# Six weight splits given to GpSimd, and the indexer's head weights computed by rows, in a decoder layer

## The chip, the cores and the metric

The kernel runs on one core of a Trainium2 chip. The metric is device time in microseconds (us), the median of three executions. A measurement of this kernel can tell a difference of about 1% from none.

## What is computed

One decoder layer on 256 tokens of width 1024, in float32. With h = RMSNorm(x), one projection of h feeds two attention branches; their outputs are merged under sigmoid gates and projected; then come a cross attention to 256 memory tokens and a mixture of 32 experts (2 for each token), and a last RMSNorm.

```python
h = rms_norm(x, norm_mix[l])
z = h @ w_in[l]
...
q_idx = z[..., OFF_IQ:OFF_IK].reshape(Bn, T, IDX_HEADS, IDX_DIM)
k_idx = z[..., OFF_IK:OFF_IW]
w_idx = z[..., OFF_IW:OFF_GA] * idx_scale
...
ob = dsa_attention(qb, kb, vb, q_idx, k_idx, w_idx, bias_b).reshape(Bn, T, W_B) @ w_ob[l]
ga = jax.nn.sigmoid(z[..., OFF_GA:OFF_GB])
gb = jax.nn.sigmoid(z[..., OFF_GB:IN_COLS])
x = x + (ga * oa + gb * ob) @ w_out[l]
```

In the second branch an indexer scores all keys: relu(q_idx k_idx) weighted over 8 heads by w_idx; the best 64 keys are kept.

## The kernel before

**Split products.** For accuracy each weight matrix of the front part, and each activation, is split into a high part (rounded to the fp32r format of TensorE) and a low part (the rest). A product is three matmuls: high by high, high by low and low by high. ScalarE writes the high part of a weight (line 1026, signal split_high), another engine then writes the low part as weight minus high part, one tensor_tensor over 128x2048 or, for the oa and ob matrices, 128x1024 numbers (low_weights, line 405). Before the change VectorE makes all of them. SPLITS lists the names in order; two buffers alternate, so a part can be made once the product two places ahead in the list has been computed. TensorE waits for the low part of a product's weights before it starts that product (weights_split). POOL_LOW names the parts that GpSimd makes: it is empty before the change. Each side has a semaphore of its own (low_set), and every wait asks for the right one.

**The order of the front part.** It is written out by hand. TensorE turns x, then computes the products iq and ikw, index scores for 4 of the 8 heads, ckv, the other index scores, and the products aq, ak, av. Nine slots (n = 0 to 8) follow: in each it computes the products of SLOT_JOBS[n], turns the probabilities of head pair n-1 (line 736), makes the scores of pair n (lines 723, 724) and weighs the values of pair n-1 (lines 755 to 757). VectorE in a slot: evacuates the oa products by multiplying them into the gate (line 1384), makes the low parts due, copies probabilities (1363), makes logits (1340 to 1348), and, once ScalarE has made the exponentials (1100), scales them (1352, 1355). Then come the four ob products (line 626), with a loop on VectorE over i = 0 to 3: multiply product obi into the gate (1400), add to the other branch (1403), a low part, and the low part of the merged activations (1406); ScalarE makes the high part of these between the last two (1149). The out products (line 640) need these activations, and the cross attention and the router follow them.

**The head weights.** The product ikw holds the index key (32 columns, repeated four times) and the 8 head weights. Before, the latter are computed with the 128x8 weights as stationary operand and the 256 tokens as moving operand (24 matmuls, line 671), giving 8 rows of 256. VectorE scales them (1284) and copies the key (1285), TensorE turns them (689), and VectorE copies the turned ones (1293), which lets the weighting (1302) start.

**GpSimd** computes inverse norms (1578, 1580) and turns the two gate tensors from tanh to sigmoid, one tensor_scalar over 128x2048 for each (1596). It does so for ga in slot 4 and for gb when the last gb product is evacuated.

**The experts.** 96 blocks of 2 MB of weights stream through 11 slots of SBUF on the SyncE queue: the first 11 as slots come free in the front part, the others one for each block that TensorE has used up (chunk_used). The first of the 8 expert steps needs the routing of all tokens, the last thing of the front part.

Of the kernel before, what the change touches and what calls it, by code (L numbers as in the profile page):

```python
# [8 lines left out]
ALU = mybir.AluOpType  # L9
# [6 lines left out]
P = 128  # L16
T, D = 256, 1024
TT = T // P
KD = D // P
# [3 lines left out]
IDX_HEADS, IDX_DIM = 8, 32  # L23
# [47 lines left out]
def shape_constants():  # L71
# [14 lines left out]
    for m, n in enumerate(dist):  # L86
        if n < 0:
            continue
        if n >= exact:
# [27 lines left out]

SLOT_JOBS = [[], ["km", "vm"], ["ga0", "ga1"], ["ga2", "ga3"], ["bq0", "bq1"], ["gb0", "gb1"], ["gb2", "oa0"],
             ["gb3", "oa1"], ["oa2", "oa3"]]
POOL_LOW = ()  # L120
IKW = 4 * IDX_DIM + IDX_HEADS


# [31 lines left out]
def decoder_layer(nc, x, mem, rel_bias, final_norm, norm_mix, w_in, ckv_norm, w_uk, w_uv, w_oa, w_ob,  # L155
                  w_out, norm_x, mem_norm, wq_x, wk_x, wv_x, wo_x, norm_moe, w_group, b_group,
                  w_router, b_router, w1, w3, w2, consts, buckets, below, out):
    with ExitStack() as ctx:
# [3 lines left out]
        def sem(name):  # L162
            return ctx.enter_context(nc.semaphore(name))
# [19 lines left out]
        with ExitStack() as early:  # L183
            h_high, h_low = (early.enter_context(nc.sbuf_tensor(f"h_{p}", [P, KD, T], F32R)) for p in ("high", "low"))
# [8 lines left out]
        gb = sb("gb", [P, KD, T])  # L193
# [6 lines left out]
        ikT = sb("ikT", [P, T])  # L200
        iw = sb("iw", [P, TT, IDX_HEADS])
        memory_kv_data = sb("memory_kv_data", [P, D])
# [34 lines left out]
        bias_rows = probT[0:2 * HEADS, 0, 0, :]  # L237
        one_hot = probT[0:BUCKETS, 1, 0, :]
        below_sb = probT[0:2 * HEADS, 1, 1, :]
        iwT = memory_kv_data[0:IDX_HEADS, 0:T]  # L240
        ckvT = iqT
        qxT = iqT
        unpicked = score
# [19 lines left out]
        ident = const[:, K_ID:K_ID + P]  # L263
# [60 lines left out]
        dve_step, pool_step = sem("dve_step"), sem("pool_step")  # L324
        sel_made, moved = sem("sel_made"), sem("moved")
        ikw_in = sem("ikw_in")
        iw_turned = sem("iw_turned")
        chunk_asked = sem("chunk_asked")

        def job(name):  # L330
# [9 lines left out]
        def job_evacuated(eng, name):  # L340
            b, n = job(name)
            eng.wait_ge(proj_free[b], n)

        def evacuates(ins, name):
            ins.then_inc(proj_free[job(name)[0]], 1)
# [55 lines left out]
        def low_weights(eng, name):  # L401

            eng.wait_ge(split_high, SPLITS.index(name) + 1)
            for (src, low), (_, high) in zip(pieces(name, w_low), pieces(name, w_high)):
                m = eng.tensor_tensor(low, src, high.bitcast(F32), ALU.subtract)  # L405
            m.then_inc(low_set[low_parts(name)[0]], 1)
# [147 lines left out]
        def _(pe):  # L554
# [18 lines left out]
            h = (h_high, h_low)  # L573
# [92 lines left out]
            for k in range(KD):  # L666
                for j, (w, x_) in enumerate(((wh, h_high), (wh, h_low), (wl, h_high))):
                    pe.matmul(o[:, 0:T], w[:, k, 0:P], x_[:, k, :], start=(k + j == 0), stop=(k == KD - 1 and j == 2))
            for k in range(KD):
                for j, (w, x_) in enumerate(((wh, h_high), (wh, h_low), (wl, h_high))):  # L670
                    m = pe.matmul(o[0:IDX_HEADS, T:2 * T], w[:, k, P:IKW], x_[:, k, :],
                                  start=(k + j == 0), stop=(k == KD - 1 and j == 2))
            end(m, "ikw")

            def index_logits(b):
# [8 lines left out]
            job_evacuated(pe, "iq")  # L684
            job_evacuated(pe, "ikw")
            index_logits(0)
            pe.wait_ge(biasrow_set, 1)
            for t in range(TT):
                m = pe.transpose(ps[:, 7, IDX_HEADS * t:IDX_HEADS * t + IDX_HEADS], iwT[:, t * P:(t + 1) * P],
                                 ident[0:IDX_HEADS, 0:IDX_HEADS])  # L690
            m.then_inc(iw_turned, 1)
            split_rows("ckv", h)
            pe.wait_ge(relu_set, 1)
            index_logits(1)
# [534 lines left out]
        def _(dve):  # L1229
# [6 lines left out]
            def then(ins):  # L1236

                mark(ins)
                dve.wait_ge(dve_step, steps[0])
# [41 lines left out]
            square(mem_sb[:, 1, :], 1, junk[:, 4:8, :].rearrange("p a b -> p (a b)"))  # L1281
            after("iq")
            o = job_computed(dve, "ikw")
            dve.tensor_scalar(iwT, o[0:IDX_HEADS, T:2 * T], IDX_HEADS ** -0.5 * IDX_DIM ** -0.5, None, ALU.mult)
            evacuates(dve.tensor_copy(ikT[:], o[:, 0:T]), "ikw")
            after("ikw")
            dve.wait_ge(rstd_set[1], 2)
            dve.tensor_scalar(mem_sb[:, 1, :], mem_sb[:, 1, :], rstd[:, 1, 1:2], None, ALU.mult).then_inc(mem_scaled[1], 1)
            dve.wait_ge(gain_in, 16 * 2)

            dve.wait_ge(const_in, 16)
            dve.wait_ge(iw_turned, 1)
            then(dve.tensor_copy(iw[:], ps[:, 7, 0:TT * IDX_HEADS].rearrange("p (t h) -> p t h", t=TT)))
            for b in range(2):
                dve.wait_ge(relu_set, b + 1)
                for h in range(4):
# [274 lines left out]
        @block.gpsimd  # L1571
        def _(pool):
            steps = [0]

            def inverse_rms(n, t, width, signal):

                steps[0] += 1
                pool.tensor_scalar(var[:, n, t], ssq[:, n, t], 1.0 / width, EPS, ALU.mult, ALU.add).then_inc(pool_step, 1)
                pool.wait_ge(pool_step, steps[0])
                pool.tensor_tensor(rstd[:, n, t], var[:, n, t], half[:, t], ALU.pow).then_inc(signal, 1)  # L1580

            def of_d_model(n):
                for t in range(TT):
                    pool.wait_ge(squares[t], n + 1)
                    inverse_rms(n, slice(t, t + 1), D, rstd_set[t])

            pool.wait_ge(half_set, 1)
            of_d_model(0)
            of_d_model(1)
            pool.wait_ge(csq_done, 2)  # L1590
            inverse_rms(4, slice(0, 2), RANK, crstd_set)
            def finish_gates(buf, branch):

                for i in range(4):
                    job_evacuated(pool, f"{branch}{i}")
                pool.tensor_scalar(buf[:], buf[:], 0.5, 0.5, ALU.mult, ALU.add).then_inc(gates_set, 1)

            finish_gates(ga, "ga")
            finish_gates(gb, "gb")
            of_d_model(2)  # L1600
            of_d_model(3)
            for t in range(TT):
                pool.wait_ge(fsq, t + 1)
                inverse_rms(5, slice(t, t + 1), D, frstd_set)
# [20 lines left out]
```

## Time and profile before

| | |
|---|---|
| median of 3 runs | 722.2 us (718.12 to 722.28) |
| profiled execution | 722.28 us |
| its span in the profile | 720.5 us, so 1.8 us lie around it |
| busy: PE, PEld | 518.2 us (72%), 328.3 us (46%) |
| busy: DVE, ACT, POOL | 203.6 us (28%), 145.0 us (20%), 16.8 us (2%) |
| HBM read | 242.53 MB |

PE is TensorE's matmuls, PEld its weight loads, DVE VectorE, ACT ScalarE, POOL GpSimd, SPq the queue of DMAs on SyncE. Times in the rows are from the start of the span.

### The profile page before, as it was taken

What the parts mean: (1) busy time and instruction counts of PE and PEld (TensorE: products, weight loads), DVE (VectorE), ACT (ScalarE), POOL (GpSimd) and SP (SyncE); (2) the same over time, 40 slices, a digit from 0 to 9 for tenths busy, and PEclk for the clock granted to TensorE, in tenths of its full rate; (3) what the DMA queues carried; (4) which work ended last, traced back from release to release, by engine and by line L of the source; (5) the groups of instructions that cost most, each with busy time, mean ns of one, the idle gap of its engine ahead of it and who ended that gap; (6) DMA issues with size and microseconds to landing.
All of it is one profiled execution on the core that took longest, in us unless ns stands there. A gap on an engine that the chain in (4) does not pass through costs nothing.

```text
span 720.5 us, 8729 instructions
## 1 busy us (share of the span) xinstructions
PE 518.2 (72%) x3798; PEld 328.3 (46%) x3798; DVE 203.6 (28%) x369; ACT 145.0 (20%) x248; POOL 16.8 (2%) x28
## 2 busy tenths in 40 slices
PE   4889999999879799795574474584575448357484
PEld 3789998898779654241131141141123114113121
DVE  4678566276775523010010010010000001001002
ACT  6444456254433422100000000000000000000002
POOL 1200001001000100000000000000000000000001
PEclk9989999999999999898797796798779779679787
DMA  8897533633379597999999999999999999999991
GB/s 288 261 353 256 177 117 117 234 118 117 118 272 409 213 372 270 430 428 427 428 427 430 427 428 429 426 428 427 428 427 429 427 428 428 428 428 427 420 390 74
DMA packets 48217, 244.21 MB, mean 339 GB/s; under 512 B 9072, under 2 KB 18480, under 8 KB 37424
## 3 DMA queue, kind: packets, MB, share of 16 engines
q1 hardware_dynamic: 48176, 243.62, 83.7%
q8 instruction: 32, 0.52, 0.3%
q14 instruction: 9, 0.07, 0.0%
HBM read 242.53 MB, written 4.22 MB: 342 GB/s over the span
## 4 chain that ended last, share of the span: by engine, by line
PE 48%; DMA 42%; DVE 4%; ACT 3%; issue 1%; SPq 1%; POOL 0%; POOLq 0%; PEldq 0%; DVEq 0%; ACTq 0%
PE ps L626 15%; DMA slots_late<-in_w 12%; PE ps L899 10%; DMA slots_own<-in_w 8%; DMA attn_data<-in_w 8%; PE ps L640 6%; PE ps L904 5%; DMA slot_spare<-in_w 4%; DMA slot_last<-in_w 4%; DMA slot_mixed<-in_w 4%; PE ps L608 2%; PE ps L971 1%; PE ps L913 1%; PE ps L561 1%; PE ps L660 1%
## 5 line engine op out<-in xcount | busy, mean ns | idle before, releaser
L899 PE MATMUL ps<-slots_own,x_sb 128*32 128x512 f32 x256 | 97.8, 672 | 20.2 <-DMA attn_data<-in_w 12.4
L899 PE MATMUL ps<-slots_late,x_sb 128*32 128x512 f32 x336 | 81.6, 675 | 41.6 <-DMA slots_own<-in_w 15.9
L405 DVE TENSOR_TENSOR w_low<-slots_own,w_high 128x2048 fp32r<-128x2048 f32 (+1 forms) x33 | 68.0, 2061 | 53.8 <-ACT w_high L1026 53.8
L1536 DVE TENSOR_TENSOR bqT<-ps,bqT 128x512 f32<-128x512 f32 x8 | 5.5, 691 | 237.6 <-ACT bqT L1203 237.6
L899 PE MATMUL ps<-slot_last,x_sb 128*32 128x512 f32 x112 | 61.0, 707 | 10.7 <-DMA slot_spare<-in_w 10.7
L904 PE MATMUL ps<-slots_own,vb 128*32 128x512 f32 x160 | 55.6, 711 | 15.7 <-DMA attn_data<-in_w 7.9
L1200 ACT ACTIVATE vb<-ps 128x256 f32<-128x256 f32 x8 | 3.1, 383 | 311.0 <-PE ps L941 311.0
L626 PE MATMUL ps<-h_high,w_high 128*128 128x256 f32 x224 | 64.8, 289 | 0.0
L626 PE MATMUL ps<-h_low,w_high 128*128 128x256 f32 x224 | 63.7, 284 | 0.0
L626 PE MATMUL ps<-h_high,w_low 128*128 128x256 f32 x224 | 63.6, 284 | 0.0
L1026 ACT ACTIVATE w_high<-slots_own 128x2048 fp32r<-128x2048 f32 (+1 forms) x33 | 56.1, 1700 | 23.4 <-PE ps L640 14.9
L899 PEld LDWEIGHTS ps<-slots_late,x_sb 128*32 128x32 f32 x336 | 21.1, 122 | 79.7 <-issue 79.7
L904 PE MATMUL ps<-attn_data,vb 128*32 128x512 f32 x128 | 45.0, 723 | 16.6 <-DMA slots_late<-in_w 8.4
L899 PE MATMUL ps<-slot_mixed,x_sb 128*32 128x512 f32 x80 | 45.9, 739 | 10.9 <-DMA attn_data<-in_w 10.9
L899 PE MATMUL ps<-attn_data,x_sb 128*32 128x512 f32 x160 | 45.1, 668 | 3.2 <-DMA slots_late<-in_w 3.2
L899 PE MATMUL ps<-slot_spare,x_sb 128*32 128x512 f32 x80 | 38.6, 711 | 10.9 <-DMA slots_own<-in_w 10.9
L626 PEld LDWEIGHTS ps<-h_high,w_high 128*128 128x128 f32 x224 | 43.4, 194 | 1.1 <-issue 1.1
L626 PEld LDWEIGHTS ps<-h_low,w_high 128*128 128x128 f32 x224 | 43.4, 194 | 0.2 <-issue 0.2
L626 PEld LDWEIGHTS ps<-h_high,w_low 128*128 128x128 f32 x224 | 43.3, 193 | 0.0
L899 PEld LDWEIGHTS ps<-slots_own,x_sb 128*32 128x32 f32 x256 | 23.0, 122 | 39.2 <-issue 39.2
L904 PE MATMUL ps<-slot_spare,vb 128*32 128x512 f32 x64 | 35.5, 718 | 7.2 <-DMA slots_own<-in_w 7.2
L1542 DVE COPY x_sb<-ps 128x512 f32<-128x512 f32 x8 | 5.5, 691 | 117.0 <-PE ps L904 117.0
(245 smaller groups left out, 976.0 us busy)
## 6 DMA issues: line engine op xcount, KB each, us to landing
slots_late<-in_w SPq DMA_DIRECT2D x27, 2048.0 KB, 34.9
slots_own<-in_w SPq DMA_DIRECT2D x26, 2048.0 KB, 34.9
attn_data<-in_w SPq DMA_DIRECT2D x18, 2048.0 KB, 33.3
slot_spare<-in_w SPq DMA_DIRECT2D x9, 2048.0 KB, 34.8
slots_own<-in_w_in SPq DMA_DIRECT2D x8, 2048.0 KB, 9.0
slot_last<-in_w SPq DMA_DIRECT2D x8, 2048.0 KB, 36.8
slot_mixed<-in_w SPq DMA_DIRECT2D x8, 2048.0 KB, 32.3
slots_own<-in_w_out SPq DMA_DIRECT2D x2, 2048.0 KB, 7.8
```

Source lines behind the costliest of these rows:

```text
L405: m = eng.tensor_tensor(low, src, high.bitcast(F32), ALU.subtract)
L561: m = pe.transpose(turned[:, k, t * P:(t + 1) * P], src[:, t, k * P:(k + 1) * P], ident)
L608: m = pe.matmul(o[:, i * n:(i + 1) * n], src[:, k, t * P:(t + 1) * P], w[:, k, c0:c0 + n], start=(k == 0), stop=(k == kk - 1))
L626: m = pe.matmul(o[:, i * T:(i + 1) * T], w[:, k, c], x_[:, k, :], start=(k + j == 0), stop=(k == kk - 1 and j == 2))
L640: m = pe.matmul(o[:, t * 256:(t + 1) * 256], x_[:, k, t * P:(t + 1) * P], w[:, k, :], start=(k + j == 0), stop=(k == KD - 1 and j == 2))
L660: m = pe.matmul(o[:, i * T:(i + 1) * T], w[:, k, i * P:i * P + P], x_[:, k, :], start=(i + k + j == 0), stop=(k == KD - 1 and j == 2), ski ...
L899: return pe.matmul(ps[SLOTS * e:SLOTS * e + SLOTS, 4 + matrix, :], xeT[:, k, SLOTS * e:SLOTS * e + SLOTS], w, start=(k == 0), stop=(k == K ...
L904: return pe.matmul(ps[SLOTS * e:SLOTS * e + SLOTS, 4 + c, :], actT[:, f, SLOTS * e:SLOTS * e + SLOTS], w, start=(f == 0), stop=(f == FC - ...
L913: m = pe.matmul(ps[:, 6 + k // 4, (k % 4) * P:(k % 4 + 1) * P], xn[:, t, k * P:(k + 1) * P], sel[:, t], start=(t == 0), stop=(t == TT - 1))
L971: m = pe.matmul(ps[:, 2 * t + c, :], selwT[:, t * P:(t + 1) * P], y_sb[:, 512 * c:512 * c + 512], start=False, stop=True, skip_group_check ...
L1026: m = act.activation(dst, src, ACT.Copy)
L1536: dve.tensor_tensor(act_sb, ps[:, 5, :].rearrange("p (q f) -> p f q", f=FC), silu_sb.rearrange("p (f q) -> p f q", f=FC), ALU.mult).then_i ...
```

## The change

Six low parts (oa0, oa1, oa3, ob1, ob3, out1) are made by GpSimd. It makes them in this order between the two gate operations and the norms; the gate operation on gb now stands behind the low part of oa3. The head weights are computed with the tokens as stationary operand and the 128x8 weights as moving operand, 48 matmuls of 8 columns, which gives them token by token. The turning, its wait and the copy behind it go; VectorE copies the key first and then scales the 128x16 head weights straight out of PSUM.

```diff
-POOL_LOW = ()
+POOL_LOW = ("oa0", "oa1", "oa3", "ob1", "ob3", "out1")
...
-            for k in range(KD):
-                for j, (w, x_) in enumerate(((wh, h_high), (wh, h_low), (wl, h_high))):
-                    m = pe.matmul(o[0:IDX_HEADS, T:2 * T], w[:, k, P:IKW], x_[:, k, :],
-                                  start=(k + j == 0), stop=(k == KD - 1 and j == 2))
+            for t in range(TT):
+                for k in range(KD):
+                    for j, (w, x_) in enumerate(((wh, h_high), (wl, h_high), (wh, h_low))):
+                        m = pe.matmul(o[:, T + 8 * t:T + 8 * t + 8], x_[:, k, t * P:(t + 1) * P], w[:, k, P:IKW],
+                                      start=(k + j == 0), stop=(k == KD - 1 and j == 2))
...
-            pe.wait_ge(biasrow_set, 1)
-            for t in range(TT):
-                m = pe.transpose(ps[:, 7, IDX_HEADS * t:IDX_HEADS * t + IDX_HEADS], iwT[:, t * P:(t + 1) * P],
-                                 ident[0:IDX_HEADS, 0:IDX_HEADS])
-            m.then_inc(iw_turned, 1)
...
-            dve.tensor_scalar(iwT, o[0:IDX_HEADS, T:2 * T], IDX_HEADS ** -0.5 * IDX_DIM ** -0.5, None, ALU.mult)
-            evacuates(dve.tensor_copy(ikT[:], o[:, 0:T]), "ikw")
+            dve.tensor_copy(ikT[:], o[:, 0:T])
+            evacuates(dve.tensor_scalar(iw[:], o[:, T:T + 16].rearrange("p (t h) -> p t h", t=TT),
+                                        IDX_HEADS ** -0.5 * IDX_DIM ** -0.5, None, ALU.mult), "ikw")
...
-            dve.wait_ge(iw_turned, 1)
-            then(dve.tensor_copy(iw[:], ps[:, 7, 0:TT * IDX_HEADS].rearrange("p (t h) -> p t h", t=TT)))
+            job_evacuated(dve, "ikw")
...
             finish_gates(ga, "ga")
-            finish_gates(gb, "gb")
+            for name in POOL_LOW:
+                low_weights(pool, name)
+                if name == "oa3":
+                    finish_gates(gb, "gb")
```

## Rows read from the trace of the kernel before

**Rows 1.** Windows: stretch, busy us (instructions) by engine, granted clock, DMA share, GB/s

```profile
276.00:282.00 6.00, 5.59 (x52) 4.28 (x56) 2.15 (x4) 0.00 (x0) 0.00 (x0) 1.00 0.33 137
282.00:322.00 40.00, 36.11 (x286) 13.68 (x282) 4.22 (x7) 2.86 (x4) 0.00 (x0) 0.91 0.98 410
322.00:705.00 383.00, 223.18 (x1555) 84.90 (x1547) 26.66 (x44) 9.69 (x20) 0.00 (x0) 0.81 1.00 423
```

**Rows 2.** The chain that ended last: start, us, what

```profile
23.11 2.82 PE ps L671 x24
...
211.38 11.01 PE ps L640 x78
```

**Rows 3.** Groups of weight loads by shape (busy us, mean ns)

```profile
L626 PEld LDWEIGHTS ps<-h_high,w_high 128*128 128x128 f32 x224 | 43.4, 194 | 1.1 <-issue 1.1
...
L757 PEld LDWEIGHTS ps<-slot_mixed,vb 128*64 128x64 f32 x16 | 2.0, 137 | 0.0
...
L671 PEld LDWEIGHTS ps<-h_high,w_low 128*8 128x8 f32 x8 | 0.7, 88 | 0.2
```

**Rows 4.** The chain within 165 to 240 us, value weighing of slot 8

```profile
191.71 0.05 PE ps L756
```

**Rows 5.** Timeline, 25 to 31 us, VectorE and TensorE

```profile
25.95 0.41 DVE L1284 TENSOR_SCALAR memory_kv_data<-ps 8x256 f32<-8x256 f32 x1 [0.93 <-PE ps L671]
26.29 0.40 DVE L1285 COPY ikT<-ps 128x256 f32<-128x256 f32 x1
...
27.57 0.23 PE L689 MATMUL ps<-const,memory_kv_data 8*128 8x8 f32 x2
...
30.82 0.17 DVE L1293 COPY iw<-ps 128x16 f32<-128x16 f32 x1
```

**Rows 6.** Timeline, VectorE and GpSimd, where both work at once

```profile
17.61 1.35 DVE L405 TENSOR_TENSOR w_low<-bqT,w_high 128x1024 fp32r<-128x1024 f32 x2
17.83 1.17 POOL L1578 TENSOR_SCALAR var<-ssq 128x1 f32<-128x1 f32 x1 [9.05 <-ACT gb L1005]
...
21.05 0.19 POOL L1578 TENSOR_SCALAR var<-ssq 128x1 f32<-128x1 f32 x1
21.32 0.55 POOL L1580 TENSOR_TENSOR rstd<-var,half 128x1 f32<-128x1 f32 x1
...
178.02 1.91 POOL L1596 TENSOR_SCALAR gb<-gb 128x2048 f32<-128x2048 f32 x1 [56.48 <-ACT gb L1120]
178.82 2.18 DVE L405 TENSOR_TENSOR w_low<-slots_own,w_high 128x1024 fp32r<-128x1024 f32 x1 [2.70 <-ACT w_high L1026]
...
714.82 0.75 DVE L1568 TENSOR_SCALAR xn<-xn,rstd 128x1024 f32<-128x1024 f32 x1
714.89 0.73 POOL L1578 TENSOR_SCALAR var<-ssq 128x1 f32<-128x1 f32 x1 [0.51 <-ACT x_sb L1005]
```

**Rows 7.** Timeline, slot 7, high part of oa3 and scaling

```profile
183.65 1.05 ACT L1026 ACTIVATE w_high<-slots_own 128x1024 fp32r<-128x1024 f32 x1
...
187.18 1.01 DVE L1355 TENSOR_SCALAR xn<-xn,erec 128x128 f32<-128x128 f32 x4
```

**Rows 8.** Timeline, end of the merge, 200 to 211 us, VectorE and ScalarE

```profile
200.84 1.22 DVE L405 TENSOR_TENSOR w_low<-slots_own,w_high 128x1024 fp32r<-128x1024 f32 x1
...
201.97 0.69 DVE L1406 TENSOR_TENSOR h_low<-slot_mixed,h_high 128x512 fp32r<-128x512 f32 x1
...
205.40 1.91 ACT L1026 ACTIVATE w_high<-slots_own 128x2048 fp32r<-128x2048 f32 x1 [0.62 <-PE ps L626]
...
207.82 0.69 DVE L1403 TENSOR_TENSOR slot_mixed<-slot_mixed,gb 128x512 f32<-128x512 f32 x1
208.43 2.28 DVE L405 TENSOR_TENSOR w_low<-slots_own,w_high 128x2048 fp32r<-128x2048 f32 x1
208.55 0.63 ACT L1149 ACTIVATE h_high<-slot_mixed 128x512 fp32r<-128x512 f32 x1 [1.24 <-DVE slot_mixed L1403]
...
210.63 0.69 DVE L1406 TENSOR_TENSOR h_low<-slot_mixed,h_high 128x512 fp32r<-128x512 f32 x1
```

**Rows 9.** Windows: TensorE's clock behind a wait (columns as in rows 1)

```profile
211.40:214.50 3.10, 3.10 (x14) 3.10 (x15) 0.29 (x1) 0.00 (x0) 0.00 (x0) 0.50 1.02 407
```

More of the change, by code:

```diff
@@ L239, in decoder_layer @@
         below_sb = probT[0:2 * HEADS, 1, 1, :]
-        iwT = memory_kv_data[0:IDX_HEADS, 0:T]
         ckvT = iqT
@@ L326, in decoder_layer @@
         ikw_in = sem("ikw_in")
-        iw_turned = sem("iw_turned")
         chunk_asked = sem("chunk_asked")
```

## The prediction

> **What bounds the kernel now.** I read the windows first, for the end. From 322 us the DMA engines are busy 1.00 of the time at 423 GB/s, from 282 us 0.98; just ahead, in 276 to 282 us, the share is 0.33 [rows 1]. So the first eleven expert blocks have landed before TensorE uses up its first one, and the other 85 stream without a pause from then on. The expert stage has a fixed length from the first block's release, and whatever moves the end of the front part moves the end of the kernel by as much, in either direction. Nothing that the change touches lies in the expert stage. In the front part the chain that ended last runs mostly on TensorE, through the matmuls that the change replaces (2.82 us [rows 2]), and passes to VectorE only near the end, where TensorE waits for slot 8's scaling and copies and then for the merged activations; it resumes at 211.38 us [rows 2]. The timeline says which VectorE instruction is last there.
>
> **Head weights.** Removed: 24 matmuls with 256 moving columns, 2.82 us [rows 2]. Added: 48 matmuls with 8 moving columns, each with a weight load of its own of 128 columns. Their arithmetic is short, so the load is the limit. Load records take 88 ns at 8 columns, 137 at 64 and 194 at 128 [rows 3]; from 8 to 128 columns that is 106 ns for 120 columns. Where loads of 64 columns follow each other with short matmuls, the pitch is 0.05 to 0.06 us [rows 4], which is 64 columns at that rate; 128 columns give 0.11 us. 48 x 0.11 = 5.3 us, so +2.5 us. Bounds: at the pitch of the 64-column loads 48 x 0.055 = 2.6 us (-0.2); if no load overlaps its neighbour, 48 x 0.19 = 9.1 us (+6.3). I take +2.5, as the pitch is measured and only scaled by columns. Given back: VectorE issued the 8x256 scaling 0.34 us ahead of the 0.40 us key copy; now the copy comes first and a 128x16 operation out of PSUM follows, which as a copy took 0.17 us, so the handover is 0.40 - 0.17 = 0.2 us shorter [rows 5]. The two turnings take 0.2 us off TensorE [rows 5]. The wait for the bias row was long satisfied. The copy at 30.82 us was not last: VectorE was busy with the memory tokens until then. The product stands at the head of a chain that TensorE itself sets up to slot 5, and no transfer is late in it, so nothing hides this. Part one: +2.5 - 0.4 = **+2.1 us**.
>
> **The price of a low part on GpSimd.** No row shows a large two-input operation there. The nearest is the one-input operation over 128x2048, 1.91 us [rows 6]; that is the lower bound, and half of it for 128x1024. For the upper one I use the one-column operations: the two-input power took 0.55 us, the one-input one 0.19 us, a ratio of 2.9 [rows 6], so 5.5 us. I take twice the one-input row, one pass for each tensor read: 3.8 us for out1 and 1.9 us for the other five. On VectorE they took 2.28 and 1.22 us [rows 8].
>
> The Trainium skill (GPSIMD Engine Reference, section "Performance versus the Vector engine") gives 4497 ns for this very operation at 2048 columns against 2293 ns on VectorE, and the trace agrees with the second (2.28). By its price the sum below would end some 1.3 us later, near 729.
>
> **The two engines exclude each other.** At 17.83 us a one-column GpSimd operation took 1.17 us and not 0.19: it ended with VectorE's two-input operation. At 178.82 us VectorE's low part took 2.18 and not 1.22 us: it had to wait for the gate operation on GpSimd, which ran until 179.93. At 714.89 us GpSimd waited for a one-input VectorE operation, 0.73 and not 0.19 us [rows 6]. So an operation on one side waits for the whole operation on the other, and I take it that this holds both ways for two-input operations and for SBUF-to-SBUF scalings.
>
> That last direction, a VectorE scaling held by GpSimd, stands in no row. The Trainium skill (SBUF — State Buffer, section on the two separate sides of SBUF) calls the shared port pair an exclusive lock held for the whole instruction, two-port modes included, which speaks against giving GpSimd long work beside a busy VectorE. Without it for scalings the slot 7 term below (0.8 us) would be nothing.
>
> **Low parts, one by one.** oa0 and oa1 stood behind the logits of slots 5 and 6, where VectorE waits for exponentials anyway: they gain nothing, and GpSimd ends before the scaling. Moving the gate operation away from 178.02 us takes 1.0 us off oa2's low part [rows 6], but slot 7's scores are late next and leave 0.3 us of it. Then:
> - Slot 7. ScalarE has oa3's high part at 184.7 us [rows 7], with the 0.6 us that TensorE gains at 184.15. GpSimd: low part to 186.1, gate operation to 188.0. The scaling (1355), ready at 186.85, waits until 188.0 against 187.18 before [rows 7]: +0.8 us. All of slot 8's copies are queued behind it on VectorE, and TensorE waits for them. The gain ahead of it is lost.
> - ob1 fits between slot 8 and the merge. ob3: GpSimd takes it when VectorE's add (1403) is over and holds the next 1406 until it ends. VectorE saves 1.22 us and waits about 1.9 us for it [rows 8]; most of this is covered by the wait for out0's high part, and I count +0.3 us.
> - out1. Its high part ended at 207.31 us [rows 8], now 1.3 us later at 208.6 since TensorE too waited for ob3. The last add (1403), at 207.82 before, is due at 208.9 and finds GpSimd at work from 208.7 to 212.5: 3.6 us of waiting. Then the add, ScalarE's high part and 1406 follow each other, 1.4 us from add to 1406, where before they lay 2.8 us apart with out1's low part between them (207.82 to 210.63 [rows 8]). 3.6 + 1.4 - 2.8 = +2.2 us.
> SyncE's first release of a slot after out1 comes about 1.8 us later, but the DMAs have idle time until 282 us. The norms queued behind out1 on GpSimd are due only after the out products. Part two: 0.8 + 0.3 + 2.2 = **+3.3 us**, with bounds of +0.2 (GpSimd at 1.0 and 1.9 us) and +6.2 (2.75 and 5.5 us).
>
> **Sum.** 722.28 + 2.1 + 3.3 = 727.7; against the median 722.2 I say **727.6 us**, +0.75%.
>
> **Rivals.**
> - *No exclusion for long operations, or GpSimd gets through between them.* For it: only one long pair is in the trace. Then slot 7 starts 0.3 us earlier, and the merge loses two low parts from VectorE; the last 1406 starts when ScalarE's high part is ready, and TensorE resumes 1.8 us earlier. 2.1 - 1.8 = +0.3, 722.5 us, not slower. It decides from the last 1403: is it on time? Against it: 2.18 us where 1.22 stands elsewhere.
> - *TensorE's clock falls during the short matmuls.* It was at its lower level, 1.2 GHz (0.50), for 3.1 us behind the wait for the merged activations, with 14 matmuls at 0.22 us each [rows 9] and not 0.12 (2.82 us over 24 [rows 2]). In the 5.3 us of new matmuls the array does very little. Index scores and ckv follow at once: 14 matmuls at +0.1 us and some 0.4 us on the scores make about +1.8 us, and +0.7 if part of the block itself is slow: 730.1 us. For it: the work in the block is nearly nothing. Against: the loads are back to back.
> - *GpSimd takes 5.5 us.* Then the last add waits for it that much longer: +6.2 + 2.1, 730.5 us.
> - *The loads overlap and run at 0.055 us.* Then part one is -0.6 and the total +2.7: 724.9 us. Against it: the 128-column loads of this number format average 194 ns, the 8-column ones 88 [rows 3].
>
> **How the numbers follow.** Forecast 0.52, no exclusion 0.14, clock 0.16, dear GpSimd 0.12, fast loads 0.06. The range, 721.0 to 732.5, holds all of these but combinations of the dear ones. 1% is 7.2 us, about what a measurement of this kernel can tell. A gain of that size would need more than VectorE's whole part in the chain of the merge: 0.03. Slower by over 1% takes the clock or a dear GpSimd on top of the forecast: 0.27. The rest, 0.70, is within 1%.
>
> **What would show it.** In the profile after: 48 matmuls of 8 columns with a pitch near 0.11 us and iw's block some 5.3 us long; ckv's first matmul 2.1 us later; GpSimd's low parts at 1.9 and 3.8 us; the scaling of slot 7 with a wait for GpSimd's gate operation; the last 1403 stretched over out1's low part, and TensorE resuming near 216.8 us against 211.38; first block release about 287.5 us. A pitch of 0.06, a last 1403 that runs beside GpSimd's operation, or a first release moved by another amount than the end would prove a step wrong.

## The result, and the profile after

The changed kernel takes 731.62 us, the median of 4 runs (731.4 to 733.34), against 721.04 us (718.12 to 722.28, 4 runs) for the kernel before beside it. The ratio is 1.0154, with a 95% interval of 1.0116 to 1.0193: slower by 10.6 us, where +5.4 was forecast. In the code after, the lines before the slots stand 2 lower (405 is 403, 640 is 638, 668 is 666, the head weights are 670), the key copy is 1278 and the new scaling 1279, and in the slots and the merge lines stand 6 lower (1355 is 1349, 1403 is 1397, 1406 is 1400). Runs 1, 3, 5 and 10 below have these numbers, the other runs those of the kernel before, but for a few lines.

The page of the profiled execution (735.96 us, about 4 us above the median) says where not to look:

```profile
span 734.2 us, 8772 instructions
## 1 busy us (share of the span) xinstructions
PE 528.3 (72%) x3820; PEld 338.3 (46%) x3820; DVE 201.0 (27%) x362; ACT 145.4 (20%) x248; POOL 34.5 (5%) x34
```

VectorE is busy 2.6 us less, GpSimd 17.7 us more, and the span is 13.7 us longer. VectorE was relieved and the kernel lost: busy time was not what it was short of. The windows of the expert stage, with the columns of rows 1:

```profile
291.00:297.00 6.00, 5.68 (x52) 4.33 (x56) 2.08 (x4) 0.00 (x0) 0.00 (x0) 1.00 0.34 137
297.00:337.00 40.00, 36.11 (x284) 13.71 (x278) 4.21 (x7) 2.86 (x4) 0.00 (x0) 0.91 0.98 411
337.00:719.00 382.00, 223.80 (x1554) 84.75 (x1546) 26.68 (x44) 9.69 (x20) 0.00 (x0) 0.80 1.00 424
```

This is the picture of [rows 1], shifted by 15 us: the pause in the transfers, then a stream without a gap. The first expert step starts at 291.32 us and not 276.40, and from there to the end it is 442.9 us, against 444.1. So the whole loss was made in the front part. Starts of stages, read from the chain of waits of both kernels, say where:

| stage starts | before | after | gained since the row above |
|---|---|---|---|
| key product (668, 666 after) | 20.26 | 22.66 | +2.4 |
| aq | 42.40 | 51.30 | +6.5 |
| slot 7 | 180.09 | 188.89 | -0.1 |
| ob | 193.19 | 202.97 | +1.0 |
| out resumes | 211.38 | 225.34 | +4.2 |
| first expert step | 276.40 | 291.32 | +1.0 |
| end of the span | 720.5 | 734.2 | -1.2 |

The +2.4 us of the first row is not the change's. No kernel of this study touches anything ahead of the key product, and yet the iq product took 5.93 us in the profile before, 7.36 in the one after, and between 5.93 and 7.91 in the ten others. Without it 11.3 us remain, close to the 10.6 us between the medians.

**The head weights** (+6.5). The chain of the kernel after, from the key product on:

```profile
22.66 2.86 PE ps L666 x24
25.52 7.04 PE ps L670 x48
32.56 0.02 issue
32.58 0.42 DVE ikT L1278
33.01 0.09 DVE iw L1279
33.10 0.14 issue
33.23 0.83 PE ps L678 x8
34.06 0.85 PE ps L679 x8
34.92 7.75 PE ps L638 x48
```

The same stretch in the kernel before, behind the handover, from its chain:

```profile
26.84 0.53 PE ps L679 x8
27.36 0.37 PE ps L680 x6
27.80 5.96 PE ps L640 x48
```

The block takes 7.04 us for 2.82 before [rows 2], the handover 0.67 us for 0.91. The index scores behind it took 0.96 us with the turnings and take 1.68 without them, and ckv takes 7.75 us for 5.96: +4.2 - 0.2 + 0.7 + 1.8 = +6.5. Nothing of ckv was changed. TensorE's timeline has the new matmuls at the forecast pitch at first:

```profile
25.49 0.25 PE L670 MATMUL ps<-w_high,h_low 128*128 128x8 f32 x1
25.60 0.25 PE L670 MATMUL ps<-w_high,h_high 128*128 128x8 f32 x1
25.71 0.25 PE L670 MATMUL ps<-w_low,h_high 128*128 128x8 f32 x1
```

From start to start it is 0.11 us. At that rate 48 would take 5.3 us. The windows show what happened to the rest (a matmul that crosses a border is counted in both windows):

```profile
25.40:28.50 3.10, 3.10 (x30) 3.10 (x30) 2.02 (x1) 0.00 (x0) 0.00 (x0) 1.00 1.10 330
28.50:32.60 4.10, 4.04 (x21) 3.95 (x20) 0.02 (x1) 0.00 (x0) 0.00 (x0) 0.52 0.51 45
34.90:38.00 3.10, 3.10 (x16) 3.10 (x15) 3.10 (x4) 2.49 (x2) 0.00 (x0) 0.50 0.99 371
38.00:42.70 4.70, 4.70 (x39) 4.57 (x40) 2.44 (x7) 0.00 (x0) 0.00 (x0) 0.90 1.06 403
```

In the kernel before, the start of ckv is this one:

```profile
28.00:31.00 3.00, 3.00 (x27) 3.00 (x27) 2.99 (x3) 2.36 (x2) 0.00 (x0) 1.00 0.54 27
```

About 3 us into the block the granted clock drops to 0.5, and it stays there until ckv has run for over 3 us: 30 matmuls in the first 3.1 us, 21 in the next 4.1; then 16 of ckv in 3.10 us, which start 0.21 us apart and not 0.12. Of the +6.5 us the pitch is 2.5, the clock 1.7 in the block, some 0.9 on the scores and 1.8 on ckv, 4.4 us together, and the handover and the turnings give 0.4 back.

**Slot 7** (+1.0). Its timeline on GpSimd and VectorE:

```profile
192.93 2.38 POOL L403 TENSOR_TENSOR w_low<-slots_own,w_high 128x1024 fp32r<-128x1024 f32 x1 [9.00 <-ACT w_high L1020]
195.28 1.91 POOL L1590 TENSOR_SCALAR gb<-gb 128x2048 f32<-128x2048 f32 x1
...
195.68 2.30 DVE L1349 TENSOR_SCALAR xn<-xn,erec 128x128 f32<-128x128 f32 x4
```

The low part of oa3 takes 2.38 us, the gate operation starts where it ends, and the scaling, ready 0.4 us later, takes 2.30 us where it took 1.01 [rows 7]. Its arithmetic did not get longer; a record's length holds the waiting too.

**The merge** (+4.2, from the start of ob to the resumption). Timeline of its end on GpSimd, VectorE and ScalarE:

```profile
211.63 2.72 POOL L403 TENSOR_TENSOR w_low<-slots_own,w_high 128x1024 fp32r<-128x1024 f32 x1 [5.77 <-ACT w_high L1020]
212.81 2.09 DVE L1400 TENSOR_TENSOR h_low<-slot_mixed,h_high 128x512 fp32r<-128x512 f32 x1 [0.70 <-ACT h_high L1143]
...
219.67 0.69 DVE L1397 TENSOR_TENSOR slot_mixed<-slot_mixed,gb 128x512 f32<-128x512 f32 x1
219.69 5.05 POOL L403 TENSOR_TENSOR w_low<-slots_own,w_high 128x2048 fp32r<-128x2048 f32 x1 [5.33 <-ACT w_high L1020]
220.40 0.63 ACT L1143 ACTIVATE h_high<-slot_mixed 128x512 fp32r<-128x512 f32 x1 [0.79 <-DVE slot_mixed L1397]
221.06 4.22 DVE L1400 TENSOR_TENSOR h_low<-slot_mixed,h_high 128x512 fp32r<-128x512 f32 x1 [0.70 <-ACT h_high L1143]
```

The last add started 0.02 us ahead of GpSimd's out1 and ran in its usual 0.69 us. As I read the two records, GpSimd waited for it and then worked until 224.7 us or so, about 4.4 us of its 5.05. The last low part of the activations was ready to start at 221.06 and ended only behind it, 4.22 us for 0.69 [rows 8]. TensorE resumes at 225.34 us. The Trainium skill (GPSIMD Engine Reference, section 3.1, "Elementwise — side-by-side cycle accounting") gives 4497 ns for a tensor_tensor add over 2048 columns of fp32 on GpSimd, and the trace agrees, with about 4.4 us for this subtraction. The Trainium skill (SBUF — State Buffer, section "SBUF: two separate sides") calls the port pair that VectorE and GpSimd share an exclusive lock, which whichever starts first holds for the whole instruction; the trace agrees, with the 4.22 us here and the 2.30 us of the scaling in slot 7.

The rest of the merge's loss has a cause that no step of the forecast had. The chain gives the first ob product 4.56 us (x24); before, three of these took 9.07 us, 3.02 each. Windows ahead of it and at its start:

```profile
200.00:203.00 3.00, 1.15 (x13) 0.94 (x13) 1.20 (x3) 0.92 (x2) 0.00 (x0) 0.96 0.85 326
203.00:206.00 3.00, 3.00 (x14) 3.00 (x15) 0.00 (x0) 0.41 (x1) 2.37 (x1) 0.50 0.00 0
```

The kernel before has this in its place:

```profile
190.00:193.00 3.00, 1.52 (x16) 1.06 (x14) 1.29 (x3) 1.20 (x3) 0.00 (x0) 1.00 1.05 405
```

TensorE waits longer for slot 8 than before (busy 1.15 of the last 3 us and not 1.52), and comes back at half its clock.

### The profile page after: what moved, and what is told of

Same layout as the page of the kernel before. It is cut to its first block, busy times and chain, and to the rows that moved or that the text cites. A ratio compares the mean times of both kernels' runs of the same rounds, so it can differ in the third digit from the quotient of the medians.

```text
span 734.2 us, 8772 instructions
## 1 busy us (share of the span) xinstructions
PE 528.3 (72%) x3820; PEld 338.3 (46%) x3820; DVE 201.0 (27%) x362; ACT 145.4 (20%) x248; POOL 34.5 (5%) x34
## 3 DMA queue, kind: packets, MB, share of 16 engines
HBM read 242.53 MB, written 4.22 MB: 336 GB/s over the span
## 4 chain that ended last, share of the span: by engine, by line
PE 48%; DMA 41%; DVE 5%; ACT 3%; issue 2%; SPq 1%; POOL 0%; POOLq 0%; PEldq 0%; DVEq 0%; ACTq 0%
PE ps L624 14%; DMA slots_late<-in_w 12%; PE ps L893 10%; DMA slots_own<-in_w 8%; DMA attn_data<-in_w 8%; PE ps L638 7%; PE ps L898 5%; DMA slot_mixed<-in_w 4%; DMA slot_last<-in_w 4%; DMA slot_spare<-in_w 4%; PE ps L606 1%; PE ps L907 1%; PE ps L658 1%; PE ps L559 1%; PE ps L965 1%
## 5 line engine op out<-in xcount | busy, mean ns | idle before, releaser
L893 PE MATMUL ps<-slots_own,x_sb 128*32 128x512 f32 x256 | 95.7, 661 | 16.4 <-DMA attn_data<-in_w 9.5
L403 DVE TENSOR_TENSOR w_low<-slots_own,w_high 128x2048 fp32r<-128x2048 f32 (+1 forms) x27 | 58.7, 2172 | 57.9 <-ACT w_high L1020 57.9
L1020 ACT ACTIVATE w_high<-slots_own 128x2048 fp32r<-128x2048 f32 (+1 forms) x33 | 56.1, 1700 | 32.4 <-PE ps L638 17.7
L893 PE MATMUL ps<-slot_mixed,x_sb 128*32 128x512 f32 x80 | 44.0, 715 | 12.4 <-DMA attn_data<-in_w 12.4
L624 PE MATMUL ps<-o_parts,w_high 128*128 128x256 f32 x192 | 36.9, 293 | 2.9 <-POOL w_low L403 2.0
```

Of the source, the lines that this page charges most:

```text
L624: m = pe.matmul(o[:, i * T:(i + 1) * T], w[:, k, c], x_[:, k, :], start=(k + j == 0), stop=(k == kk - 1 and j == 2))
L893: return pe.matmul(ps[SLOTS * e:SLOTS * e + SLOTS, 4 + matrix, :], xeT[:, k, SLOTS * e:SLOTS * e + SLOTS], w, start=(k == 0), stop=(k == K ...
L1020: m = act.activation(dst, src, ACT.Copy)
```

## The experiments

My theory, after the trace: the two parts of the change are independent and add up; the first is the pitch of the loads plus a fall of the clock that the short matmuls bring about; the second is GpSimd holding VectorE at slot 7 and at the end of the merge. A first rival: the first part is the pitch alone, and the clock in that profile was chance, as in the iq product. A second: the losses of slot 7 and the merge follow from the later start, and not from what GpSimd does in them. Each pair of times is this kernel and the kernel before on the same chip.

**1. The head weights by rows alone.** The changed kernel without GpSimd's low parts:

```diff
-POOL_LOW = ("oa0", "oa1", "oa3", "ob1", "ob3", "out1")
+POOL_LOW = ()
...
-            for name in POOL_LOW:
-                low_weights(pool, name)
-                if name == "oa3":
-                    finish_gates(gb, "gb")
+            finish_gates(gb, "gb")
```

> Only the head weights are computed by rows; all low parts stay on VectorE and the gate operations keep their place. Theory A (two parts that add, clock counted): the 48 short matmuls start at a pitch of 0.11 us, the granted clock falls to 0.50 inside the block, the block lasts about 7 us against 2.8, scores and ckv lose another 2.5 us, and slot 7 and the merge cost nothing: +6.5 us in the span from the block's start to the first aq product, and 727 to 728 us where before has 721. Theory B (the GpSimd part carries nearly all, an early delay of TensorE is made up later): 722 to 723 us.

Measured: 726.51 us (722.58 to 731.14, 11 runs) against 720.69; 1.008 [1.0052, 1.0108], +5.8 us. The pitch alone, less what is given back, would give 2.1. In its profile the block is 6.39 us and ckv 6.84 us long, the clock falling a little later into the block than in the profile after and returning earlier; from the key product to aq it loses 3.8 us and not the 6.5 that I expected, and 2.4 us from the key product to the end of the span. The median says 5.8. Its timed executions lie 8.6 us apart, and one profile does not settle what the clock costs in the others. Slot 7 and the merge are those of before (13.11 and 18.18 us).

**2. GpSimd's low parts alone.** The kernel before with the other part:

```diff
-POOL_LOW = ()
+POOL_LOW = ("oa0", "oa1", "oa3", "ob1", "ob3", "out1")
...
-            finish_gates(gb, "gb")
+            for name in POOL_LOW:
+                low_weights(pool, name)
+                if name == "oa3":
+                    finish_gates(gb, "gb")
```

> Only the six low parts go to GpSimd, with the gate operation behind oa3's; the head weights stay as before. Theory A: GpSimd takes 2.4 us for 128x1024 and 4.4 us for 128x2048, slot 7's scaling is held by the gate operation (+1.0 us), the wait behind it lets the clock fall so that ob0 takes 4.5 us and not 3.0 (+1.4), and the last low part of the merge is held by out1 (+2.1 net): +4.5 to +5.5 us, 725.5 to 726.5 us where before has 721. Theory B: 729 us or more, nearly the whole loss. Theory C (the profiled execution of the changed kernel was an unlucky one and long operations do not hold each other in others): 721 us or less.

Measured: 726.51 us (724.04 to 729.27, 10 runs) against 720.69; 1.0065 [1.0043, 1.0087], +5.8 us. 5.8 + 5.8 is 11.6, against 10.6 and (run 10) 11.3 for both together, and by the ratios 0.8% and 0.65% against 1.54% and 1.44%: by the timed runs the parts add up. The second rival is out, since slot 7 and the merge lose the same without the longer head-weight block. Its profile has it where the one after has it: slot 7 and 8 +1.0, the first ob product 4.47 us, the merge 22.26 us for 18.19. Two pieces of its chain:

```profile
195.99 4.47 PE ps L626 x24
...
213.98 4.23 DVE h_low L1406
```

The profiles alone would not have shown that the parts add up. From the start of the key product to the end of the span run 1 loses 2.4 us and run 2 loses 4.9, together 7.2, where both profiles of the changed kernel lose 11.3. Most of the difference is the front of run 1, 3.8 us and not 6.5; another 0.9 us or so is the expert stage, which is a little shorter in both runs than in the profile before, and so is counted twice.

**3. The short matmuls between long ones.** If a run of short matmuls is what lets the clock fall, mixing each with a matmul of 256 columns should hold it. From run 1:

```diff
                 for j, (w, x_) in enumerate(((wh, h_high), (wh, h_low), (wl, h_high))):
-                    pe.matmul(o[:, 0:T], w[:, k, 0:P], x_[:, k, :], start=(k + j == 0), stop=(k == KD - 1 and j == 2))
-            for t in range(TT):
-                for k in range(KD):
-                    for j, (w, x_) in enumerate(((wh, h_high), (wl, h_high), (wh, h_low))):
+                    last = k == KD - 1 and j == 2
+                    pe.matmul(o[:, 0:T], w[:, k, 0:P], x_[:, k, :], start=(k + j == 0), stop=last,
+                              skip_group_check=True)
+                    for t in range(TT):
                         m = pe.matmul(o[:, T + 8 * t:T + 8 * t + 8], x_[:, k, t * P:(t + 1) * P], w[:, k, P:IKW],
-                                      start=(k + j == 0), stop=(k == KD - 1 and j == 2))
+                                      start=False, stop=last, skip_group_check=True)
```

> As e1, but each 256-column key matmul is followed at once by two of the 8-column ones, so that the array is never left with short matmuls alone. Theory A (load pitch and clock are two separate costs): the clock stays at 1.00, the key and head weight block together takes 24 x 0.12 + 48 x 0.11 = 8.2 us against 5.7 before, ckv stays at 5.9 us: +2.5 us less 0.4, 723 us where before has 721, some 4 us less than e1. Rival (the pitch alone is the cost, the clock would fall anyway): as e1.

Measured: 729.75 us (726.13 to 731.69, 6 runs) against 720.69; 1.0117 [1.0082, 1.0152]. This idea of mine fell: nothing was won. By the medians it is 3 us slower than run 1, though the two intervals overlap; in the profiles it takes 4.2 us longer from the key product to aq. Windows of its profile:

```profile
22.00:25.00 3.00, 3.00 (x28) 3.00 (x27) 1.76 (x1) 1.20 (x1) 0.00 (x0) 0.95 1.05 386
25.00:28.00 3.00, 3.00 (x16) 3.00 (x15) 0.53 (x1) 0.00 (x0) 0.00 (x0) 0.50 1.10 336
```

PE reads 3.00 busy of 3.00 us in both, a third of the matmuls are long, and the clock still falls, at about 24.75 us. So the mixture does not hold the clock, and what would hold it no run here shows. Now the key product runs slowly as well: both take 11.6 us (20.77 to 32.34) where the key product and the old head weights took 5.67. Against the first rival: in all five profiles with the short matmuls (after, runs 1, 3, 5 and 10) the clock is lost there, and ckv takes 6.84 to 8.10 us; in the seven without them the granted clock is 1.00 there, and ckv takes 5.95 or 5.96 us. The two lengths of the iq product do not go with it: it was short in runs 3 and 5 (5.95 and 5.94 us), where the clock was lost, and long in run 6 (7.90), where it was not.

**4. out1 behind the last activations.** In the kernel before, VectorE's loop makes out1's low part while TensorE waits for the activations alone. One line is moved:

```diff
-                after(f"ob{i}")
+                if i < 3:
+                    after(f"ob{i}")
...
+            after("ob3")
```

> The kernel before, with one line moved: VectorE makes out1's low part behind the last low part of the merged activations and not ahead of it. Theory A (that low part is what TensorE waits for at the end of the merge, and out1's is not needed for another 5 us): TensorE resumes 1.4 us earlier, 719.6 us where before has 721; in the profile the last 1406 starts when ScalarE's high part is ready. Rival (the stall's end is set by ScalarE or a transfer): no change.

Measured: 718.91 us (717.0 to 720.79, 12 runs) against 720.69; 0.997 [0.9949, 0.9991]. In its timeline, VectorE:

```profile
206.62 0.69 DVE L1403 TENSOR_TENSOR slot_mixed<-slot_mixed,gb 128x512 f32<-128x512 f32 x1
208.00 0.69 DVE L1407 TENSOR_TENSOR h_low<-slot_mixed,h_high 128x512 fp32r<-128x512 f32 x1 [0.70 <-ACT h_high L1149]
208.62 2.28 DVE L405 TENSOR_TENSOR w_low<-slots_own,w_high 128x2048 fp32r<-128x2048 f32 x1
```

The last low part ends 2.07 us after the add starts, for 3.50 before [rows 8]; the merge takes 16.77 us for 18.19. So out1's low part at this place did cost VectorE's chain 1.4 us. Giving it to another engine was no remedy, putting it in another order was, though the whole effect in time is 0.3%.

**5. 32 short matmuls.** From run 1, one of the three products left out, w_low by h_high of the head weights; this kernel leaves out that part of the computation:

```diff
-                    for j, (w, x_) in enumerate(((wh, h_high), (wl, h_high), (wh, h_low))):
+                    for j, (w, x_) in enumerate(((wh, h_high), (wh, h_low))):
...
-                                      start=(k + j == 0), stop=(k == KD - 1 and j == 2))
+                                      start=(k + j == 0), stop=(k == KD - 1 and j == 1))
```

> As e1, but the product of the low part of the head weights with the high part of the tokens is left out: 32 short matmuls, not 48. Theory A (the pitch of the 128-column load, then the clock once the array has had little to do for some 3 us): block 32 x 0.111 = 3.6 us, the clock falls at its end or just behind, so it is +0.8 us by the pitch and between 0 and +2 us by the clock: 721.5 to 723.5 us where before has 721 and e1 726.5. Rival (short matmuls cost a fixed amount, however many): 725 us or more.

Measured: 723.82 us (720.37 to 727.02, 12 runs) against 721.16; 1.003 [1.0002, 1.0058], +2.7 us. The chain of its profile:

```profile
23.00 3.48 PE ps L670 x32
...
28.84 8.10 PE ps L638 x48
```

and its windows:

```profile
22.00:25.00 3.00, 3.00 (x30) 3.00 (x28) 2.29 (x1) 0.58 (x1) 0.00 (x0) 1.00 1.05 387
25.00:28.00 3.00, 2.31 (x26) 2.25 (x29) 0.51 (x2) 1.44 (x1) 0.00 (x0) 0.81 1.07 356
28.00:31.00 3.00, 3.00 (x18) 2.35 (x15) 2.50 (x2) 2.56 (x3) 0.00 (x0) 0.50 0.50 22
```

32 matmuls take 3.48 us, 0.109 each: the pitch, free of the clock. That is +0.7 us on the 24 long ones. The clock falls just behind the block, in 25 to 28 us (0.81), and the bill comes to ckv, 8.10 us for 5.96, and to the scores. So the slow clock is a cost that the block hands on, and with it the time came out 0.3 us above the 721.5 to 723.5 us expected.

**6. The gate operation earlier.** From run 2, so that it no longer meets slot 7's scaling:

```diff
-                if name == "oa3":
+                if name == "oa1":
```

> As e2, but GpSimd makes the gate operation on gb behind the low part of oa1, ahead of oa3's. Theory A: slot 7's scaling is no longer held (-1.0 us) and the wait ahead of ob0 is as short as before, so that the clock stays at 1.00 there (-1.4 us): 724 us where e2 has 726.5. Rival (GpSimd's low part of oa3 itself makes the products late): as e2.

Measured: 725.64 us (723.63 to 729.31, 12 runs) against 721.16; 1.0065 [1.0041, 1.0089], the same ratio as run 2. Its profile does show what the move does, on GpSimd:

```profile
178.98 1.91 POOL L1596 TENSOR_SCALAR gb<-gb 128x2048 f32<-128x2048 f32 x1 [2.92 <-ACT gb L1120]
185.73 2.38 POOL L405 TENSOR_TENSOR w_low<-slots_own,w_high 128x1024 fp32r<-128x1024 f32 x1 [4.84 <-ACT w_high L1026]
```

The scaling is back at 1.01 us. But the low part of oa3, made until 188.12 us, is then what TensorE waits for, and the two slots together are only 0.3 us shorter than in run 2. ob0 is back at 3.15 us, at a granted clock of 1.00. In the profile that makes 1.6 us; I had expected 2.4, and the timed runs do not bear it out: the same ratio as run 2. What the move is worth in time stays open.

**7. out1 back on VectorE.** From run 2:

```diff
-POOL_LOW = ("oa0", "oa1", "oa3", "ob1", "ob3", "out1")
+POOL_LOW = ("oa0", "oa1", "oa3", "ob1", "ob3")
```

> As e2, but out1's low part is made by VectorE again. Theory A: at the end of the merge VectorE makes it in 2.28 us between the last add and the last low part of the activations, as before, and nothing is held for 4.4 us: -2.1 us, 724.4 us where e2 has 726.5. Rival (slot 7 and ob3 carry the loss, out1's hold is covered): as e2.

Measured: 724.51 us (722.01 to 727.93, 12 runs) against 721.16; 1.0042 [1.0016, 1.0068]: +3.4 us where run 2 had +5.8. The merge takes 20.21 us for 22.26 in run 2, and from the resumption to the first expert step it is 65.21 us for 65.97. So out1 costs 2.1 us in the merge. Behind it, up to the first expert step, the four profiles with out1 on GpSimd (after, runs 2, 6 and 10) take 65.97 to 66.00 us and the eight without it 63.74 to 65.21: out1 costs 0.8 us there or more, and how much the spread does not tell. It is again the clock: the first 78 matmuls of the out products take 11.65 us in run 2 and 11.01 in the profile before, but 9.62 in run 9, whose merge is that of before. What is left of the merge's loss, 2.0 us, is the slow first product (4.53 for 3.02 us) and 0.5 us for ob3.

**8. Three moves on VectorE.** Run 4, and two more changes of order: slot 6's low part behind the probability copies, and the gate operation on gb behind VectorE's low part of oa2:

```diff
-                    if i == 0:
+                    if i == 0 and n != 6:
                         after(name)
...
                     copy_probT(n - 1)
+                if n == 6:
+                    after(names[0])
...
             finish_gates(ga, "ga")
+            weights_split(pool, "oa2")
             finish_gates(gb, "gb")
```

> The kernel before with e4's move and two more: in slot 6 VectorE evacuates oa0 and copies the probabilities before it makes gb3's low part, and GpSimd's gate operation on gb waits until VectorE has made oa2's low part. Theory A: TensorE no longer waits 2 us in slot 6 for copies queued behind gb3's low part, of which some 0.8 us is won before gb3's own product waits for that low part; the gate operation no longer stretches oa2's low part (0.3 us). With e4's 1.4 us and a shorter cold stretch behind it: 2.5 to 3.5 us less than before, 717.2 to 718.2 us where before has 720.7 and e4 718.9. Rival: as e4.

Measured: 719.44 us (716.39 to 720.91, 12 runs) against 721.16; 0.9964 [0.9939, 0.9989]. That is run 4's gain; I had expected 717.2 to 718.2 us, and the two added moves can't be told from none. Runs 4 and 8 are the only versions here that are faster than both kernels.

**9. Two low parts where VectorE waits anyway.** The kernel before with

```diff
-POOL_LOW = ()
+POOL_LOW = ("oa0", "oa1")
...
             finish_gates(ga, "ga")
+            for name in POOL_LOW:
+                low_weights(pool, name)
             finish_gates(gb, "gb")
```

> The kernel before with only oa0's and oa1's low parts on GpSimd and the gate operation on gb behind them. Theory A: both were made on VectorE behind the logits, where it waits for exponentials anyway, and GpSimd's 2.4 us end before the scaling wants the port: nothing is won and nothing lost, within 0.3 us of before in the profile's slots 5 and 6 and within 0.2% in time. Rival (any long operation on GpSimd holds up VectorE): 1 to 2 us slower.

Measured: 721.71 us (718.44 to 723.86, 12 runs) against 721.37; 0.9997 [0.9974, 1.002]. GpSimd in its timeline:

```profile
161.03 2.41 POOL L405 TENSOR_TENSOR w_low<-slots_own,w_high 128x1024 fp32r<-128x1024 f32 x1 [38.08 <-ACT w_high L1026]
174.11 2.40 POOL L405 TENSOR_TENSOR w_low<-slots_own,w_high 128x1024 fp32r<-128x1024 f32 x1 [10.68 <-ACT w_high L1026]
```

Twice VectorE's 1.22 us, and nothing gained or lost: no one was waiting. Nor do all operations exclude each other: a maximum over 128x512 that VectorE had begun at 160.94 us (0.68 us long) did not hold up the first of these two, and an addition that reads PSUM (161.54 us) was not held by it, with 0.42 us for 0.41 in slot 7 before.

**10. The changed kernel again**, with no edit.

> The changed kernel once more, beside the kernel before on one chip. Theory A: e1's and e2's losses add: 5.8 + 5.8 = 11.6 us by their medians, at most 1.5% to 1.6% over before; the product iq, which nothing of the change touches, takes anything from 5.9 to 7.9 us, as the first profile of the changed kernel had 7.4 and that of before 5.9. Rival (the parts overlap): 8 us or less.

Measured: 732.66 us (730.46 to 735.07, 6 runs) against 721.37; 1.0144 [1.0114, 1.0174], +11.3 us. Its profile repeats the one after where it matters: block 7.07, ckv 7.72, last low part of the activations 4.23 us. Its iq product took 7.34 us.

## Why the prediction was right, and where it was not

The direction was right, and so were the fixed length of the expert stage and the two places of the loss. The size was not: +10.6 us for +5.4, and slower by over 1%, to which the forecast gave 0.27 where it gave 0.70 to the rest within 1%. That 731.62 us still lies in the range, 0.9 us below its end, is in part luck: no single rival gives it (730.1 and 730.5 us), and it took the clock in the block, a dearer GpSimd and, on top of them, clock losses behind the longer waits that no step had priced. Some two thirds of what it missed is one rival that it had priced too low and set aside.

- **Expert stage, passed on one to one.** Held in all 12 profiles: 442.9 to 444.8 us from the first expert step to the end. The prediction wanted the first release and the end to move by the same amount; they moved by 14.9 and 13.7 us, a difference inside those 1.9 us.
- **Head weights, pitch 0.11 us, +2.5.** Right: 0.11 us until the clock falls, and 32 of them in 3.48 us in run 5. The loads overlap just so far as scaled by columns; the rivals of 0.055 us and of 0.19 us are out.
- **Given back, 0.4.** The handover gave 0.24, the turnings about the rest.
- **The clock in the block.** This step failed. I gave it 0.16 because "the loads are back to back", and priced it at +2.5. They were back to back (PEld busy 3.95 of 4.10 us), and the clock fell all the same. It happened in every profile with the short matmuls, and cost 4.4 us in the one after: I had let the low clock last for 3.1 us, as it does behind the wait [rows 9], and had it begin near the end of the block. It lasted from 28.5 us to beyond 38, through half of the block, the scores and half of ckv.
- **GpSimd's price, 1.9 and 3.8 us.** Too low: 2.4 and about 4.4 (2.37 to 2.41 us for 128x1024 in every profile, but for ob3's record of 2.57 to 2.73 us, which begins while VectorE's add is running). The measured times are a quarter and a sixth longer than the terms; the end at 5.5 us was too high.
- **Exclusion both ways, scalings too.** Right: the scaling of slot 7 took 2.30 us, and back at 1.01 in run 6. The term was +0.8 and slot 7 and 8 lost 1.0. The rival without exclusion is out. The 0.3 us gained ahead of it are there too: slot 7's first logits stand 8.80 - 8.48 = 0.3 us nearer.
- **ob3, +0.3.** 0.5 to 0.6: the activations' low part took 2.09 us for 0.69.
- **out1, +2.2.** Measured 2.1 in the merge (run 7), but by another instruction. I had the last add (1403) held by GpSimd; it got in 0.02 us ahead, and the last 1406 was held in its place. Two errors met: GpSimd started later against the add than I had it, and worked longer. That the term comes out is luck.
- **The clock ahead of ob0 and behind the merge.** Not in the forecast: +1.5 us and, with out1, 0.8 us. Each wait that I lengthened brought a second price behind it. I had read this effect in [rows 9] and used it only as evidence for a rival.

By parts: the first was forecast at 2.1 and is 5.8 by the medians (6.5 in the profile), the second 3.3 and is 5.8 (4.7 by the ratio, 4.9 in the profile). What stays open: why run 1's median is 2.0 us above what its profile shows up to aq and 3.4 above what it shows to the end, what it is in the short matmuls that lets the clock fall, and why the iq product has two lengths.

## What to carry to other kernels

An edit that replaces long matmuls by many short ones is to be priced with the clock, and with the matmuls behind it that pay for it, even where TensorE shows no idle time. A second engine is no help to VectorE where the two exclude each other and it takes twice as long: ask for each piece whether VectorE was the one that someone waited for, and if so change its order first (one moved line gave 0.3%, six operations given away cost 0.65%). And add to each lengthened wait of TensorE what its clock takes afterwards.

## What the runs showed that I had not expected

- TensorE's clock fell from 1.00 to 0.50 in the middle of a block without a pause between its records (21 matmuls in 4.10 us, PE busy 4.04). The Trainium skill (TensorE: Matmul & The Clock Gate, section "HAM oscillation — how this bites in real kernels") ties such falls to idle gaps between bursts of matmuls. The trace agrees ahead of ob0 (busy 1.15 of 3.00 us), but in the block, and in run 3 with 3.00 busy of 3.00 us, the measurement differs. Few stationary columns alone do not bring it about: the old head weights had 8 stationary columns and 256 moving ones, and ran at 2.82 / 24 = 0.12 us each [rows 2], at a granted clock of 1.00.
- Which operation of the merge was held hung on 0.02 us: the add at 219.67, GpSimd at 219.69. It was no accident of one profile: in the three others with out1 on GpSimd (runs 2, 6 and 10) the add is 0.01 to 0.03 us ahead, and the last low part of the activations is held for 4.22 us.
- With the same instructions and the same place in the program, the iq product took 5.93 to 7.91 us in 12 profiles. A single profile is not to be compared with another to better than 2 us here, and stages should be compared from a common mark.
